# One expert layer's quads in another order, and the next layer's first loads behind its last ones

## The chip, the cores and the metric

The kernel runs on one core of a Trainium2 chip. The core has TensorE (PE), VectorE (DVE), ScalarE (ACT), GpSimd (Pool) and SyncE (SP), each with its own instruction queue, and 16 DMA engines that move weights from HBM. The metric is the device time of one execution in microseconds (us); 2220.55 us is the median of three runs of the kernel before, which lie between 2219.17 and 2226.1.

## What is computed

The reference is a stack of four layers on 256 tokens of width 1024, all in float32. The layer that matters here is the second one's feed-forward: eight experts with hidden width 2816, two of them chosen for each token.

```
def moe_swiglu(u, router_w, w1, w3, w2):
    logits = (tokens @ router_w).astype(F32)
    top_vals, top_idx = lax.top_k(logits, TOP_K)
    gates = jax.nn.softmax(top_vals, axis=-1)
    ...
    def run_block(args):
        tok_idx, e = args
        xb = tokens[tok_idx]
        return (jax.nn.silu(xb @ w1[e]) * (xb @ w3[e])) @ w2[e]
    ...
    out = jnp.zeros((N, D), y.dtype).at[slot_tok].add(y)
```

Behind it comes the first layer of a second block, `z = x @ w_in_a[j]` and so on, whose weights are the chunks za2, za1, za0 (`w_in_a`) and woA0, woA1 (`w_out`).

## The kernel before

**Blocks, chunks, quads.** The hidden width of each expert is cut into 11 steps of 256 columns (`FSTEP`); an expert's step is a block, and there are 88. The tokens of an expert are padded to chunks of 32: the list [3, 3, 3, 3, 3, 2, 2, 1] in `MOE1` gives the chunks of the expert at each of eight positions. Position 0 is always expert 0; which experts stand at positions 1 to 7 is found at run time by sorting (`order_experts`, L3003), written to `held` (L3023) and read by SP and Pool in `expert_at` (L622 to L630).

Four blocks form a quad, and there are 22. The last list of `MOE1` (L286), one entry per quad, says from which of two streams its four blocks come: 0 is the stream of positions 0 to 4 (three chunks each), 1 that of positions 5 to 7 (two, two and one chunk), 2 takes one block of the latter and three of the former. A quad of three-chunk blocks has 12 pieces of 32 tokens, worked in three rounds of four pieces, one piece for each 32-column part of PE's array. A quad of two-chunk blocks has two rounds.

**PE's order** is written out in `quad_segments` (L1538). A quad takes four segments (s = 0 to 3), each with a quarter of the contraction: `up_quarter` (L1415, matmuls of L1426) for each round, 16 matmuls of 128x512 per full round; then `down` (L1450, L1463) for one block of the quad before, 24 matmuls for a three-chunk block and 16 for a two-chunk one; then at most one job: a gather of token columns (L1370), the turn of a unit's places (L1475) or one scatter (L1485). The hidden block of each round is turned in place (L1437).

**The weights.** SP loads the up weights in `quad_loads` (L768): quarter s of a quad goes into ring slot s as soon as PE is through with quarter s of the quad before (semaphores `moe_quarter` and `moe_upped`, L774 and L776). A quarter is two loads of 1024 KB, and with two experts in a quad each is cut in two. Pool loads the down weights, 1024 KB a block, into four slots of `dreg` (L643): block i when the downs of block i - 4 are done (L639). The first four down blocks are loaded ahead of the layer.

**The end of the layer.** PE's last quad is followed by four downs (blocks 84 to 87), the turn of the last unit's places and four scatters. The ring slots are free for the next layer when the last round's ups are done: SP then issues za2, za1, za0 and woA0 into the four slots (`load`, L696 to L701), and woA1 when za2 has been used.

Of the kernel before, what the change touches and what calls it, by code (L numbers as in the profile page):

```python
# [40 lines left out]
RING = 4  # L41
# [149 lines left out]
class QuadMoe(Moe):  # L191
# [85 lines left out]
    def needs_parts(self, q):  # L277
# [5 lines left out]
U_FFN = TT * NSTEP  # L283
GATHERS1 = [[0], [1, 5], [2, 6, 7], [3, 4]]
MOE1 = QuadMoe("1", NSTEP, [3, 3, 3, 3, 3, 2, 2, 1], 1, [[0], [1], [2], [3], [4], [5, 6], [7]], [[0, 1, 2, 3, 4], [5, 6, 7]],
               [0, 0, 1, 0, 1, 0, 0, 1, 0, 2, 0, 1, 0, 0, 1, 0, 0, 1, 0, 0, 1, 1])  # L286
SIZES2 = [2, 2, 2, 1, 1, 2, 2, 3, 1, 2, 2, 2, 1, 1, 1, 1]
UNITS2 = [[0, 1], [2, 3, 4], [5, 6], [7], [9, 8], [10, 11], [12, 13, 14, 15]]
QUARTERS2 = [range(0, 5), range(5, 9), range(9, 14), range(14, 16)]
# [97 lines left out]
def two_blocks(nc, A, out):  # L387
# [3 lines left out]
    with ExitStack() as ctx:  # L391
# [5 lines left out]
        def sem(name):  # L397

            if name not in sems:
                sems[name] = ctx.enter_context(nc.semaphore(name))  # L400
            return sems[name]
# [208 lines left out]
        def spilled(eng, m):  # L610
            eng.wait_ge(sem("flag_ready"), 1 + MOES.index(m))
            return eng.value_load(flag[0:1, MOES.index(m):MOES.index(m) + 1], min_val=0, max_val=1)
# [32 lines left out]
        def unrolled(m):  # L645
            return 1 if m is MOE1 else m.steps

        def baton_bin(m):
            return 4 + 7 * m.steps + 2

        def baton_at(m, b, r, c, h):

            return b * (2 * baton_bin(m)) + r * baton_bin(m) + c * (7 * unrolled(m)) + (5 + 7 * h)
# [22 lines left out]
        def _(sp):  # L676
# [19 lines left out]
            def load(name):  # L696
                s, n = g_at[name]
                slot_free(s)
                w = 32 if name == "gates" else NCH
                sp.dma_start(ring[:, s, :, 0:w], wsrc[name]).then_inc(sem(f"chunk_in{s}"), 16)  # L700
                holder[s] = name  # L701
# [66 lines left out]
            def quad_loads(m, w1, w3):  # L768

                known = {}  # L770
                for q in range(m.quads):
                    for s in range(RING):
                        if q and s < 3:
                            sp.wait_ge(sem("moe_quarter"), m.before["quarter"] + 3 * (q - 1) + s + 1)  # L774
                        elif q:
                            sp.wait_ge(sem("moe_upped"), m.before["upped"] + m.quad_rounds[q - 1][-1] + 1)  # L776
                        else:
                            slot_free(s)
                        for i, w in enumerate((w1, w3)):
                            for p, lo, width, at in m.runs(q):  # L780
                                rows = w(expert_at(sp, m, known, p)).rearrange("(k p) n -> p k n", p=P)
                                sp.dma_start(quads[:, s, i, :, at:at + width], rows[:, 2 * s:2 * s + 2, lo:lo + width]).then_inc(  # L782
                                    sem(f"moe_up_in{s}"), 16)
                for s in range(RING):
                    holder[s] = ("moe_upped", m.before["upped"] + m.rounds)

            def second_loads(m, w1, w3, w2):

                with sp.If(spilled(sp, m) > 0):
                    with sp.Fori(0, m.experts) as b:  # L790
                        for r in range(2):
                            with sp.Fori(0, m.steps // unrolled(m)) as c:
                                for h in range(unrolled(m)):
                                    f = bass.ds(c * FSTEP, FSTEP) if m is MOE1 else slice(h * FSTEP, (h + 1) * FSTEP)
                                    sp.wait_ge(sem(f"baton{m.name}"), baton_at(m, b, r, c, h))
                                    for i, w in enumerate((w1, w3)):
                                        sp.dma_start(ring[:, 0, :, i * FSTEP:(i + 1) * FSTEP],
                                                     w(b, c).rearrange("(k p) n -> p k n", p=P)[:, :, f]).then_inc(
                                            sem(f"second_in{m.name}"), 16)
                                    sp.dma_start(dring[:, 0, :, :], w2(b, c)[f, :].rearrange("(j p) n -> p j n", p=P)).then_inc(  # L800
                                        sem(f"second_in{m.name}"), 16)
                    sp.wait_ge(sem(f"baton{m.name}"), 1 + 2 * m.experts * baton_bin(m))
# [11 lines left out]

            quad_loads(MOE1, lambda e: A["l1_moe_w1"][e], lambda e: A["l1_moe_w3"][e])
            second_loads(MOE1, lambda b, c: A["l1_moe_w1"][b], lambda b, c: A["l1_moe_w3"][b], lambda b, c: A["l1_moe_w2"][b])
            for n in ["za2", "za1", "za0", "woA0", "woA1"]:
                load(n)
            for l, m in ((0, MOEA), (1, MOEB)):
# [1583 lines left out]
        def _(dve):  # L2403
# [627 lines left out]
            def order_gates(m):  # L3031


                i = MOES.index(m)
                f, n, two, down, by_expert, fuller, each, holds, named, held_by = sorting(m)
                count, spare = sm[:, 352:352 + m.experts], sm[:, 336:336 + m.experts]
                _, spare_at = ranked[m]
                dve.tensor_copy(at_gates[:, :, 0:f], gates[:, :, 0:f])
                step(dve.tensor_tensor(each, held_by, by_expert(gates), ALU.mult))
                step(dve.tensor_reduce(at_gates[:, :, f:m.experts], each, axis=AX.X, op=ALU.add))  # L3040
                dve.tensor_copy(spare[:, 0:f], spare_at[:, 0:f])
                step(dve.tensor_tensor(fuller, holds.rearrange("p a e -> p e a"), two(spare_at[:, f:m.experts]), ALU.mult))
                step(dve.tensor_reduce(spare[:, f:], fuller, axis=AX.X, op=ALU.add))
                for t in range(TT):
                    dve.tensor_tensor(rest[:, t, 0:m.experts], place[:, t, 0:m.experts], spare, ALU.add)
                step(dve.tensor_tensor(count, count, spare, ALU.add))
                step(dve.reduce_max(sm[:, 300:301], count, axis=AX.X))
                step(dve.tensor_scalar(flag[:, i:i + 1], sm[:, 300:301], float(CAP), None, ALU.is_gt), "flag_ready")
# [282 lines left out]
```

## Time and profile before

| what | us |
|---|---|
| median of three runs | 2220.55 |
| the profiled execution | 2227.97 |
| its span, first to last instruction | 2226.3 |
| PE busy in the span | 2059.7 (93%) |

The profile is one execution. Busy time of an engine is not the same as being the bound: PE's matmuls are pipelined, and the share is a mean over stages with different limits. So the views to read are those by stretch of time and by wait. DMA share is the mean busy share of the 16 DMA engines, and a value a little above 1 means full.

### The profile page before, as it was taken

To read this page: it belongs to the slowest core of one execution; us is meant where nothing else is said; L and a number is where in the kernel's file an instruction comes from. 1 tells how busy PE (TensorE), PEld (TensorE's weight loads), DVE (VectorE), ACT (ScalarE), POOL (GpSimd) and SP (SyncE) were. 2 spreads that over 40 slices of the span, in tenths; PEclk is the share of its full clock that TensorE was granted. 3 is DMA by queue.
4 is the path that set the end of the run, shared out by engine and by line. 5 is a ranking of instruction groups with operands and counts; after the bars stand their busy time and mean duration, and the time that the engine had idled before them with its cause. 6 is when DMAs were issued, how large, how long until landed. Compare 5 with 4: busy or idle time off the path is not lost.

```text
span 2226.3 us, 29938 instructions
## 1 busy us (share of the span) xinstructions
PE 2059.7 (93%) x12404; PEld 1012.2 (45%) x12404; DVE 539.2 (24%) x1297; ACT 375.0 (17%) x870; POOL 114.6 (5%) x274
## 2 busy tenths in 40 slices
PE   7998999999999899999999999869799978979995
PEld 4574556777787443222222222235433326643331
DVE  2133572323248210000000001012411113231113
ACT  2112343000126321000101000012111002021110
POOL 2000001000000000000000000000000100000010
PEclk9999999999999999999999999979799999989997
DMA  9322439777441489999999999971699994089995
GB/s 362 104 92 98 152 109 341 269 275 248 176 151 39 185 310 364 412 407 398 406 401 411 409 398 412 413 286 38 264 399 422 421 404 167 24 361 423 422 402 219
DMA packets 192296, 645.29 MB, mean 290 GB/s; under 512 B 11651, under 2 KB 44891, under 8 KB 156315
## 3 DMA queue, kind: packets, MB, share of 16 engines
q1 hardware_dynamic: 165984, 472.02, 55.6%
q0 software_dynamic: 25552, 171.04, 18.9%
q8 instruction: 103, 1.69, 0.3%
q10 hardware_dynamic: 619, 0.23, 0.0%
q14 instruction: 38, 0.31, 0.0%
HBM read 642.20 MB, written 1.05 MB: 289 GB/s over the span
## 4 chain that ended last, share of the span: by engine, by line
PE 77%; DMA 10%; SPq 5%; DVE 4%; issue 2%; ACT 2%; DVEq 0%; ACTq 0%; POOLq 0%
PE bank L1426 13%; PE bank L993 12%; PE bank L1463 9%; PE bank L1004 9%; PE bank L1409 7%; PE bank L1331 7%; DMA ring<-in_l_moe_w 5%; SPq L782 4%; DMA ring<-in_w_up 4%; PE bank L1342 3%; PE bank L1382 3%; PE bank L1494 2%; PE bank L1649 2%; PE bank L1485 1%; PE bank L1370 1%
## 5 line engine op out<-in xcount | busy, mean ns | idle before, releaser
L1426 PE MATMUL bank<-ring,wide 128*32 128x512 f32 x3520 | 413.5, 600 | 24.5 <-DMA ring<-in_l_moe_w 22.9
L1463 PE MATMUL bank<-dreg,RB 128*32 128x512 f32 x2592 | 316.8, 608 | 7.9 <-DMA dreg<-in_l_moe_w 3.8
L1426 PEld LDWEIGHTS bank<-ring,wide 128*32 128x32 f32 x3520 | 108.3, 110 | 280.6 <-issue 249.4
L1409 PE MATMUL bank<-ring,wide 128*32 128x512 f32 x1408 | 175.9, 623 | 22.2 <-DMA ring<-in_w_up 20.8
L3077 DVE TENSOR_TENSOR H<-SG,bank 128x256 f32<-128x256 f32 x82 | 34.7, 423 | 660.0 <-ACT SG L2142 660.0
L1463 PEld LDWEIGHTS bank<-dreg,RB 128*32 128x32 f32 x2592 | 79.8, 111 | 193.0 <-issue 187.9
L1004 PE MATMUL bank<-wide,ring 128*128 128x256 f32 x704 | 154.7, 381 | 0.0
L1331 PE MATMUL bank<-wide,ring 128*128 128x256 f32 x704 | 153.7, 379 | 0.8 <-DVE MODX L2561 0.8
L1004 PEld LDWEIGHTS bank<-wide,ring 128*128 128x128 f32 x704 | 134.3, 191 | 18.4
L1331 PEld LDWEIGHTS bank<-wide,ring 128*128 128x128 f32 x704 | 133.2, 190 | 20.1 <-issue 1.4
L3104 DVE TENSOR_TENSOR TOK<-bank,TOK 128x512 f32<-128x512 f32 x84 | 57.9, 691 | 315.8 <-PE bank L1485 162.6
L993 PE MATMUL bank<-ring,wide 128*128 128x512 f32 x288 | 128.4, 601 | 0.2 <-ACT wide L1899 0.2
L2142 ACT ACTIVATE SG<-bank 128x256 f32<-128x256 f32 x82 | 31.4, 383 | 558.5 <-PE bank L1426 398.9
L993 PE MATMUL bank<-ring,T 128*128 128x512 f32 x256 | 111.3, 592 | 0.2 <-ACT T L1899 0.2
L1409 PEld LDWEIGHTS bank<-ring,wide 128*32 128x32 f32 x1408 | 45.9, 114 | 125.0 <-issue 121.3
L643 POOL DMA_DIRECT2D dreg<-in_l_moe_w x88 | 46.6, 530 | 809.1 <-PE bank L1463 644.5
L993 PEld LDWEIGHTS bank<-ring,wide 128*128 128x128 f32 x288 | 54.8, 193 | 64.9 <-issue 64.6
L1382 PE MATMUL bank<-arena,X 128*128 128x256 f32 (+1 forms) x256 | 72.9, 437 | 9.3 <-DVE arena L2983 9.3
L1382 PEld LDWEIGHTS bank<-arena,X 128*128 128x128 f32 x256 | 65.1, 335 | 28.0 <-issue 26.2
L993 PEld LDWEIGHTS bank<-ring,T 128*128 128x128 f32 x256 | 48.2, 190 | 58.8 <-issue 58.8
L2149 ACT ACTIVATE RB<-bank 128x256 f32<-128x256 f32 x82 | 31.5, 384 | 215.6 <-PE bank L1446 124.8
L643 POOL DMA_DIRECT2D dreg<-in_w_down x64 | 33.8, 529 | 624.4 <-PE bank L1463 362.0
(471 smaller groups left out, 1797.2 us busy)
## 6 DMA issues: line engine op xcount, KB each, us to landing
ring<-in_l_moe_w SPq DMA_DIRECT2D x120, 1024.0 KB, 16.4
dreg<-in_l_moe_w POOLq DMA_DIRECT2D x88, 1024.0 KB, 8.5
dreg<-in_w_down POOLq DMA_DIRECT2D x64, 1024.0 KB, 11.5
ring<-in_w_gate SPq DMA_DIRECT2D x56, 1024.0 KB, 11.5
ring<-in_w_up SPq DMA_DIRECT2D x56, 1024.0 KB, 16.1
ring<-in_l_mod_w SPq DMA_DIRECT2D x24, 2048.0 KB, 8.6
ring<-in_l_moe_w SPq DMA_DIRECT2D x40, 768.0 KB, 11.9
ring<-in_l_ffn_w SPq DMA_DIRECT2D x22, 1024.0 KB, 14.8
```

Of the source, the lines that this page charges most:

```text
L643: eng.dma_start(dring[:, s, :, :], w2(e)[f, :].rearrange("(p j) n -> p j n", p=P)).then_inc(sem(f"moe_down_in{s}"), 16)
L782: sp.dma_start(quads[:, s, i, :, at:at + width], rows[:, 2 * s:2 * s + 2, lo:lo + width]).then_inc(sem(f"moe_up_in{s}"), 16)
L993: m = pe.matmul(o[:, lo:lo + n], src[:, k, t * P:(t + 1) * P], w[:, k, 0:n], start=k == first, stop=k == last)
L1004: m = pe.matmul(o[:, i * T:(i + 1) * T], w[:, k, (2 * j + i) * P:(2 * j + i + 1) * P], src[:, k, :], start=k == 0, stop=k == KC - 1)
L1331: m = pe.matmul(banks[first + w][:, j * T:(j + 1) * T], ring[:, s, k, (2 * w + j) * P:(2 * w + j + 1) * P], T1[:, k, :], start=k == 0, sto ...
L1342: m = pe.matmul(banks[4 + 2 * t + n][:, :], hidden_cols[st % 2][:, j * T + t * P:j * T + (t + 1) * P], dring[:, s, j, n * NCH:(n + 1) * NC ...
L1382: i = pe.matmul(o[:, j * w:(j + 1) * w], src[:, t, :].rearrange("p (d k) -> p k d", k=KC)[:, k, :], PMQ[q % 2][:, t, 0:w], start=t == 0, s ...
L1409: mm = pe.matmul(banks[r % 2][32 * g:32 * g + 32, :].rearrange("p (w n) -> p w n", w=2), tokens_of(m.order[i][0], c, k), w, start=k == 0, ...
L1426: mm = pe.matmul(banks[r % 3][32 * g:32 * g + 32, :].rearrange("p (w n) -> p w n", w=2), tokens_of(m.order[i][0], c, k), quads[:, s, :, k ...
L1463: mm = pe.matmul(banks[4 + 2 * m.lane(m.unit(m.order[i][0])) + h][32 * g:32 * g + 32, :], HQ[:, r % 4, j, 32 * q:32 * q + 32], dring[:, i ...
L1494: pe.matmul(o[:, :], PTMs[u % 2][:, 2 * h + t, :], YS[:, h * NCH:(h + 1) * NCH], start=True, stop=True).then_inc(sem("moe_scattered"), 1)
L3104: dve.tensor_tensor(v, o[:, :], v, ALU.add).then_inc(sem("moe_added"), 1)
```

## The change

The list of quads in `MOE1` gets another order at places 1 to 7, counted from 0: 0, 1, 0, 1, 0, 0, 1 becomes 1, 1, 0, 0, 0, 1, 0. The number of quads of each stream and all places from 8 on stay. The jobs, which are given out by the blocks that are done, follow: the turn and the scatters of expert 0 come four segments later.

In SP's program, four waits are put between the loads of this layer and the chunk loads of the next: each of the last four down blocks (84 to 87) must have landed.

```
 MOE1 = QuadMoe("1", NSTEP, [3, 3, 3, 3, 3, 2, 2, 1], 1, [[0], [1], [2], [3], [4], [5, 6], [7]], [[0, 1, 2, 3, 4], [5, 6, 7]],
-               [0, 0, 1, 0, 1, 0, 0, 1, 0, 2, 0, 1, 0, 0, 1, 0, 0, 1, 0, 0, 1, 1])
+               [0, 1, 1, 0, 0, 0, 1, 0, 0, 2, 0, 1, 0, 0, 1, 0, 0, 1, 0, 0, 1, 1])
...
             second_loads(MOE1, lambda b, c: A["l1_moe_w1"][b], lambda b, c: A["l1_moe_w3"][b], lambda b, c: A["l1_moe_w2"][b])
+            for i in range(MOE1.blocks - RING, MOE1.blocks):
+                sp.wait_ge(sem(f"moe_down_in{i % RING}"), MOE1.before[f"down_in{i % RING}"] + 16 * (i // RING + 1))
             for n in ["za2", "za1", "za0", "woA0", "woA1"]:
                 load(n)
```

## Rows read from the trace of the kernel before

**Rows 1.** Busy us of each engine by stretch, PE clock, DMA share, GB/s; the layer.
```profile
core 0: us, PE busy (x) PEld busy (x) DVE busy (x) ACT busy (x) POOL busy (x), PEclk, DMA share, GB/s
790.00:820.00 30.00, 30.00 (x258) 12.23 (x254) 1.26 (x3) 7.74 (x17) 0.00 (x0) 1.00 0.77 282
820.00:870.00 50.00, 50.00 (x422) 19.06 (x418) 1.27 (x3) 7.21 (x18) 3.19 (x6) 1.00 0.88 330
870.00:1455.00 585.00, 565.12 (x4798) 163.79 (x4794) 41.03 (x87) 47.19 (x120) 40.19 (x76) 0.99 1.03 406
```
**Rows 2.** The same view, the start of the second quad.
```profile
820.00:824.00 4.00, 4.00 (x38) 1.67 (x31) 0.00 (x0) 0.00 (x0) 0.27 (x1) 1.00 0.26 67
```
**Rows 3.** PE in order of time (start us, us, instructions): second quad, segment starts.
```profile
824.57 5.36 PE L1426 MATMUL bank<-ring,wide 128*32 128x512 f32 x48
...
833.93 5.36 PE L1426 MATMUL bank<-ring,wide 128*32 128x512 f32 x48
```
**Rows 4.** PE in order of time: a segment of the third quad, two-chunk.
```profile
861.81 3.64 PE L1426 MATMUL bank<-ring,wide 128*32 128x512 f32 x32
865.26 2.76 PE L1463 MATMUL bank<-dreg,RB 128*32 128x512 f32 x24
867.95 1.57 PE L1370 MATMUL bank<-arena,XN 128*128 128x192 f32 x8
869.45 3.64 PE L1426 MATMUL bank<-ring,wide 128*32 128x512 f32 x32
```
**Rows 5.** PE in order of time: three-chunk segments behind a two- and a three-chunk quad.
```profile
891.01 5.33 PE L1426 MATMUL bank<-ring,wide 128*32 128x512 f32 x48
896.16 1.90 PE L1463 MATMUL bank<-dreg,RB 128*32 128x512 f32 x16
897.87 5.33 PE L1426 MATMUL bank<-ring,wide 128*32 128x512 f32 x48
...
980.37 5.33 PE L1426 MATMUL bank<-ring,wide 128*32 128x512 f32 x48
...
988.10 5.33 PE L1426 MATMUL bank<-ring,wide 128*32 128x512 f32 x48
```
**Rows 6.** PE in order of time: a hidden turn, a job turn, a scatter.
```profile
855.51 0.44 PE L1437 MATMUL bank<-ident,H 128*128 128x128 f32 x2
...
931.26 0.66 PE L1475 MATMUL bank<-ident,T 128*128 128x128 f32 x4
...
938.50 1.13 PE L1485 MATMUL bank<-T 128*128 128x512 f32 x2
```
**Rows 7.** PE in order of time: first matmuls of places 9, 10 and 11.
```profile
1063.41 1.92 PE L1426 MATMUL bank<-ring,wide 128*32 128x512 f32 x16
...
1099.39 1.92 PE L1426 MATMUL bank<-ring,wide 128*32 128x512 f32 x16
...
1133.36 1.90 PE L1426 MATMUL bank<-ring,wide 128*32 128x512 f32 x16
```
**Rows 8.** PE's waits in 960:1423 (us in total, times, longest us).
```profile
PE bank L1426 <- DMA ring<-in_l_moe_w: 7.6, 10, 1.6
```
**Rows 9.** DVE in order of time: the expert numbers are written.
```profile
780.67 0.17 DVE L3023 TENSOR_SCALAR held<-sm 128x7 int32<-128x7 f32 x1
```
**Rows 10.** SP's DMA issues in order of time, the next layer's first chunks.
```profile
1464.53 6.97 SPq L700 DMA_DIRECT2D ring<-in_w_in_a  x3
```
**Rows 11.** The chain that ended last, in order of time (start us, us, what).
```profile
1466.84 7.67 DMA dreg<-in_l_moe_w
...
1493.74 13.96 PE bank L1004 x64
```
**Rows 12.** Line L643, Pool's down loads: from issue to landing.
```profile
DMA to landing us min/median/max: 6.7/9.1/23.9
```
**Rows 13.** DMA issues (KB each, median us to landing): in the first quad, and za2.
```profile
ring<-in_l_moe_w SPq DMA_DIRECT2D x2, 1024.0 KB, 5.9
...
ring<-in_w_in_a SPq DMA_DIRECT2D x1, 2048.0 KB, 10.3
```

More of the change, by code:

```diff
@@ L285 @@
 MOE1 = QuadMoe("1", NSTEP, [3, 3, 3, 3, 3, 2, 2, 1], 1, [[0], [1], [2], [3], [4], [5, 6], [7]], [[0, 1, 2, 3, 4], [5, 6, 7]],
-               [0, 0, 1, 0, 1, 0, 0, 1, 0, 2, 0, 1, 0, 0, 1, 0, 0, 1, 0, 0, 1, 1])
+               [0, 1, 1, 0, 0, 0, 1, 0, 0, 2, 0, 1, 0, 0, 1, 0, 0, 1, 0, 0, 1, 1])
 SIZES2 = [2, 2, 2, 1, 1, 2, 2, 3, 1, 2, 2, 2, 1, 1, 1, 1]
@@ L816, in _ @@
             second_loads(MOE1, lambda b, c: A["l1_moe_w1"][b], lambda b, c: A["l1_moe_w3"][b], lambda b, c: A["l1_moe_w2"][b])
+            for i in range(MOE1.blocks - RING, MOE1.blocks):
+                sp.wait_ge(sem(f"moe_down_in{i % RING}"), MOE1.before[f"down_in{i % RING}"] + 16 * (i // RING + 1))
             for n in ["za2", "za1", "za0", "woA0", "woA1"]:
```

## The prediction

> **What bounds the kernel now.** I read the page first (its 40 slices), then the busy time and DMA rate of stretches inside the first expert layer, then PE's order of time there, PE's waits, and last the chain at the layer's end. Three stretches of it matter [rows 1]. From 870 to 1455 the DMA engines are full: share 1.03, 406 GB/s for 585 us. Before that they are not: 282 GB/s in 790:820, 330 GB/s in 820:870, with holes such as the 67 GB/s of 820:824 [rows 2], while PE is busy 100% in both. So early PE is the bound and the weight stream waits for slots; later the stream is the bound. Against 406 GB/s the stretch 820:870 loses (1 - 330/406) x 50 = 9.4 us of stream time. Whatever stream time is lost early and not won back is paid at the end, because the last two quads (one round each) only wait for weights.
>
> Why the holes are there: a quad brings 12 x 1024 KB = 12.58 MB, 31.0 us at 406 GB/s, 7.75 us per quarter. A segment of the second quad takes 9.36 us [rows 3]: 48 up matmuls (three rounds), 24 down matmuls and a gather. A segment frees one ring quarter and one down slot, so nothing more can be asked for until it is over. A two-chunk quad with the same downs and gather has 7.64 us per segment [rows 4], just below 7.75.
>
> **The change, first part: the order of quads.** As lists of two- (D) and three-chunk (T) quads, places 1 to 7 counted from 0, the order T D T D T T D becomes D D T T T D T. From place 8 on everything is as before, and the number of matmuls, DMAs and jobs is the same. I take the first quad as unchanged: its 282 GB/s stays, since no down slot is free and its ups and gathers are the same.
>
> Prices of a segment, start to start: T behind T 7.73, T behind D 6.86 [rows 5]; D behind T 7.64 - 1.50 for the gather = 6.14; D behind D 3.45 + 1.71 = 5.16 [rows 4, 5]. Per round there is a turn of the hidden block, 0.44; a job turn 0.66, a scatter 1.13 [rows 6]. So, in us of PE against 31.0 of the stream (surplus is what PE asks for faster than it can land):
> place 1 (D, four gathers) 30.6 + 0.9 = 31.5, the stream loses 0.5;
> place 2 (D behind D, three gathers) 20.6 + 4.5 + 0.9 = 26.0, surplus 5.0;
> place 3 (T behind D) 28.8, surplus 7.2;
> place 4 (T behind T) 32.2, surplus 6.0;
> place 5 (the same with one turn and one scatter) 34.0, surplus 3.0;
> place 6 (D behind T, three scatters) 28.9, surplus 5.1;
> place 7 (T behind D) 28.8, surplus 7.3;
> place 8 (now behind a T) 32.2, surplus 6.1;
> place 9, 36.0 by its rows of before, surplus 1.1;
> place 10, 34.0 [rows 7], short by 1.9: the stream stands still for about 1.9 us there.
> Place 1 also keeps a hole at its start. Before, 820:824 loses (1 - 67/406) x 4 = 3.3 us [rows 2]; the first quarter of the next quad is now freed 16 matmuls earlier, 16 x 3.45 / 32 = 1.7 us [rows 4], and the look-up of an expert number that SP does there moves one quad forward; I leave 1.0 (between 0 and 1.5). Sum: 9.4 - 0.5 - 1.0 - 1.9 = 6.0 us of stream time won.
>
> The other side of the same sum: PE can come to the last two quads earlier only by what it waited for weights until then, 7.6 us in 10 waits between 960 and 1423 [rows 8]. 6.0 stays under that. Bounds: 0 (the stream stands still later for all that it won) and 7.6. A loss is excluded by the order itself: from place 8 on nothing is different, PE has the same work behind it there, and it asks for each quarter no later than before.
>
> What is moved with it. Expert position 5 (a looked-up expert) is now loaded in place 1, so SP needs its number a quad earlier, when the first quarter of the first quad is through; DVE has written that number at 780.84 [rows 9], before that quad began, and PE needs the quarter only four segments later, so a microsecond more on SP costs nothing. The second gather group must be taken before place 1 instead of place 2: its last part is in the third segment of the first quad, one whole segment (48 up matmuls) ahead; nothing is queued behind that wait but PE itself. The results and scatters of the first expert come four segments later, both the eviction and the first down that needs its banks, so their distance stays.
>
> **Second part: SP's waits.** Four waits on the last four down blocks stand ahead of the next layer's chunk loads. Queued behind them on SP are five loads (za2, za1, za0, woA0, woA1); the first three were issued from 1464.53 on and took SP until 1471.50 [rows 10]; now all go at the landing of the last down block, 1466.84 + 7.67 = 1474.51 [rows 11]. What it gives: the last down load took 7.67 us from issue to landing with chunk loads on the same engines, and PE waited for it [rows 11]; the shortest of the 88 took 6.7 [rows 12], so 1.0 us. Bounds: 0, and 1.8 by the nearest load without company, a 1024 KB load of the SP queue in the first quad, 5.9 us [rows 13]. I take 1.0, the row of the same queue. What it costs: za2 took 10.3 us to land beside the down load [rows 13], so it lands at about 1473.5 + 10.3 = 1483.8, and PE reads it first at 1493.74 [rows 11], 1 us earlier now: 8.9 us of cover, the tail of scatters, adds and the norm. It costs nothing while that holds, and a microsecond for each that it lands past 1492.7. The later chunks load in 2.1 / 0.406 = 5.2 us each, while the first alone feeds 13.96 us of matmuls [rows 11].
> The Trainium skill (DMA: Bandwidth & Descriptors, Anatomy of one DMA — SWDGE (gpsimd) path) puts a load on that path at 2.0 us plus its bytes over 436 GB/s, an estimate of 4.4 us for this one. By that the last load would save 3.3 us and the whole 9.3, 2211.2 us; no load of the trace was as short, so the rows' 1.0 stays in the sum.
>
> **Sum.** 6.0 + 1.0 = 7.0 us. The profiled execution took 2227.97 us (span 2226.3 and 1.67 around it), so 2221.0 of it; the median of the runs, 7.4 us below the profiled one, gives 2220.55 - 7.0 = 2213.5 us.
>
> **Rivals.** (a) The stream runs dry later. Where it does better than 406 GB/s, say 412, a quad lands in 30.5 us, and the nine places from 2 to 10 lose 9 x 0.5 = 4.5 us of surplus: it stands still 6.4 us at place 10, the first part gives 1.5 and the time is 2218.0. For it: three T quads in a row, and the surplus above ends near zero. Against it: 406 is the mean of 585 us, and PE did wait 7.6 us for weights.
> (b) The 330 GB/s of 820:870 is a limit of the stream and not of the demand. Then PE waits in places 1 and 2 instead, the first part gives 0, and the time is 2219.6. Against it: a hole of 67 GB/s right behind a load that has landed is no limit of the stream.
> (c) The ceiling of the stream is lower than I read it: if it were about 358 GB/s, 820:870 would lose only 3.9 us, less 0.5 and 1.0 and with nothing run dry 2.4, with the second part 3.4, so 2217.2. The Trainium skill (DMA: Bandwidth & Descriptors, Where 436 GB/s comes from) says that HBM, at about 358 GB/s for a core, binds such loads. The trace's 406 GB/s speaks against it here.
> (d) Slower: the next layer's first chunk comes late. Place: PE's first read of za2. If the four chunk loads (8.4 MB) share the engines side by side instead of going one after another, za2 lands with the last: 8.4 / 0.406 = 20.7 us, 2.5 for the start (an estimate: 10.3 less 3.15 MB at 406 GB/s) and 1.75 MB of row loads that Pool issues in the meantime, 4.3 us; about 1473.5 + 27.5 = 1501.0, 8.3 us past 1492.7. It decides from a landing 19.2 us after the issue on, and the kernel is slower than before from 26.2 on. At this price the time is 2213.5 + 8.3 = 2221.8. Against it: 10.3 us for the first chunk beside the down load, with three more behind it.
>
> **How the numbers follow.** Chances: the forecast 0.62, (a) 0.20, (b) 0.08, (c) 0.02, (d) 0.08. About 0.3% (6.7 us, below 2213.9 or above 2227.2) is what a measurement can tell from no change. The forecast's own range goes from 2220.55 - 9.4 - 1.8 = 2209.4, should the cap by waits not hold, to about 2217; seven tenths of it lie below 2213.9, with a little of (a): faster 0.46. Slower by as much is half of (d) and what I can't name: 0.05. The rest is no change, 0.49. The range takes in (a) and (c): 2209.5 to 2218.5.
>
> **What would show it.** Right: 820:870 near 400 GB/s; segments of place 1 near 7.6 us instead of 9.36; fewer waits for ring weights than 7.6 us before the last two quads; the last down load near 6.7 us; PE reading za2 without a wait. Wrong: the holes come back between 1060 and 1135 (rival a), PE waits for weights before 900 (b), PE waits at za2 (d).

## The result, and the profile after

The changed kernel takes 2210.61 us (median of six runs, 2208.28 to 2212.82); the kernel before, run beside it, 2220.92. The ratio is 0.9947 with an interval of 0.9935 to 0.9960: 11.8 us of 2220.9 less, between 8.9 and 14.4 (the two medians alone differ by 10.3). The prediction said 7.0 us less and 2213.5. The profiled execution has a span of 2209.8 us, against 2226.3 before; that execution of the kernel before took 7.4 us more than the first median, 2220.55, so differences between the two profiles are read stretch by stretch and not as a whole.

The stretches of the layer after the change, in the columns of [rows 1]:

```profile
core 0: us, PE busy (x) PEld busy (x) DVE busy (x) ACT busy (x) POOL busy (x), PEclk, DMA share, GB/s
790.00:820.00 30.00, 30.00 (x258) 12.24 (x250) 1.27 (x3) 7.75 (x17) 0.00 (x0) 1.00 0.77 282
820.00:870.00 50.00, 50.00 (x416) 19.73 (x412) 1.27 (x3) 8.28 (x19) 3.72 (x7) 1.00 1.00 389
820.00:824.00 4.00, 4.00 (x36) 1.87 (x32) 0.00 (x0) 0.92 (x2) 0.55 (x1) 1.00 0.97 342
870.00:1440.00 570.00, 560.98 (x4784) 163.09 (x4776) 40.50 (x87) 46.24 (x117) 39.76 (x75) 0.99 1.03 405
1100.00:1140.00 40.00, 40.00 (x350) 11.60 (x346) 2.66 (x5) 2.22 (x6) 2.65 (x5) 1.00 1.00 390
```

The first quad is as it was. The hole of 67 GB/s at 820 [rows 2] is a stretch of 342, and 820:870 moves 389 GB/s in place of 330 [rows 1]: at 406 it now loses 50 x 17 / 406 = 2.1 us instead of 9.4, a gain of 7.3. A weak spot of 390 GB/s has come up at 1100:1140, worth 40 x 16 / 406 = 1.6 us. What is left, 5.7 us, is what the first part should bring.

PE in order of time, segment starts of place 1, and the first matmuls of place 20, the last quad but one:

```profile
822.81 3.64 PE L1428 MATMUL bank<-ring,wide 128*32 128x512 f32 x32
830.46 3.64 PE L1428 MATMUL bank<-ring,wide 128*32 128x512 f32 x32
...
1403.62 1.90 PE L1428 MATMUL bank<-ring,wide 128*32 128x512 f32 x16
```

A segment of place 1 takes 7.65 us in place of 9.36 [rows 3]. Place 20 begins at 1403.62, where the kernel before had this row:

```profile
1411.07 1.90 PE L1426 MATMUL bank<-ring,wide 128*32 128x512 f32 x16
```

PE's waits for up weights in 780:1423, 7.6 us in ten before [rows 8], are down to 1.9 in two:

```profile
PE bank L1428 <- DMA ring<-in_l_moe_w: 1.9, 2, 1.3
```

The end of the layer, first the chain that ended last (start us, us, what), then SP's issues:

```profile
1457.38 5.08 DMA dreg<-in_l_moe_w
1462.47 0.04 issue
1462.51 1.11 PE bank L1465 x8
...
1465.36 1.11 PE bank L1487 x3
1466.49 2.48 DVE TOK L3106 x4
...
1475.94 3.67 PE bank L1075 x16
1479.62 13.98 PE bank L1006 x64
```

```profile
1462.64 4.67 SPq L700 DMA_DIRECT2D ring<-in_w_in_a  x3
1467.36 26.64 SPq L700 DMA_DIRECT2D ring<-in_w_out  x2
```

The last down load takes 5.08 us in place of 7.67 [rows 11], and SP begins the next layer's chunks at 1462.64, at its landing. PE still goes from the transposes of the norm into za2 with no wait. That much was forecast, but not the size of the load, and not this: the last down and the scatter behind it run nearly twice as fast. In order of time, with PE's idle time ahead of a row in brackets, the kernel before and then the changed one:

```profile
1474.56 1.94 PE L1463 MATMUL bank<-dreg,RB 128*32 128x512 f32 x8 [3.78 <-DMA dreg<-in_l_moe_w]
...
1478.32 3.87 PE L1485 MATMUL bank<-T 64*128 64x512 f32 x8 [0.78 <-ACT T L2156]
...
1493.65 6.71 PE L1004 MATMUL bank<-wide,ring 128*128 128x256 f32 x30
```

```profile
1462.51 1.06 PE L1465 MATMUL bank<-dreg,RB 128*32 128x512 f32 x8 [1.18 <-DMA dreg<-in_l_moe_w]
...
1465.36 2.08 PE L1487 MATMUL bank<-T 64*128 64x512 f32 x8 [1.20 <-ACT T L2158]
...
1479.41 14.19 PE L1006 MATMUL bank<-wide,ring 128*128 128x256 f32 x64
```

The same eight matmuls take 1.06 us and not 1.94, the scatter 2.08 and not 3.87, and from the start of the last down to the first matmul on za2 it is 16.9 us and not 19.1. The stretch that holds the two, before and after, shows the granted clock (the third column from the right): 0.50, the lower of the two levels, against 1.00.

```profile
1474.00:1482.00 8.00, 6.67 (x20) 2.45 (x20) 1.29 (x2) 1.61 (x3) 0.00 (x0) 0.50 1.05 388
```

```profile
1462.50:1467.50 5.00, 3.73 (x20) 1.62 (x20) 1.00 (x2) 1.58 (x3) 0.00 (x0) 1.00 0.69 241
```

### The profile page after: what moved, and what is told of

It reads as the page before. It is cut to its first block, busy times and chain, and to the rows that moved or that the text cites. A ratio compares the mean times of both kernels' runs of the same rounds, so it can differ in the third digit from the quotient of the medians.

```text
span 2209.8 us, 29940 instructions
## 1 busy us (share of the span) xinstructions
PE 2051.5 (93%) x12404; PEld 1012.2 (46%) x12404; DVE 538.7 (24%) x1297; ACT 375.5 (17%) x870; POOL 115.0 (5%) x274
## 4 chain that ended last, share of the span: by engine, by line
PE 79%; DMA 9%; SPq 4%; DVE 4%; issue 2%; ACT 2%; DVEq 0%; ACTq 0%; POOLq 0%
PE bank L1428 16%; PE bank L995 12%; PE bank L1465 10%; PE bank L1006 9%; PE bank L1333 7%; PE bank L1411 6%; DMA ring<-in_w_up 6%; PE bank L1344 3%; SPq L782 3%; PE bank L1384 3%; DMA ring<-in_l_moe_w 2%; PE bank L1496 2%; PE bank L1651 2%; PE bank L1372 1%; PE bank L1075 1%
## 5 line engine op out<-in xcount | busy, mean ns | idle before, releaser
L643 POOL DMA_DIRECT2D dreg<-in_l_moe_w x88 | 46.8, 532 | 799.7 <-PE bank L1465 635.0
L1384 PEld LDWEIGHTS bank<-arena,X 128*128 128x128 f32 x256 | 64.6, 335 | 27.5 <-issue 26.2
L643 POOL DMA_DIRECT2D dreg<-in_w_down x64 | 33.8, 529 | 622.1 <-PE bank L1465 362.0
## 6 DMA issues: line engine op xcount, KB each, us to landing
ring<-in_l_ffn_w SPq DMA_DIRECT2D x22, 1024.0 KB, 14.4
```

Source lines behind the costliest of these rows:

```text
L643: eng.dma_start(dring[:, s, :, :], w2(e)[f, :].rearrange("(p j) n -> p j n", p=P)).then_inc(sem(f"moe_down_in{s}"), 16)
L1384: i = pe.matmul(o[:, j * w:(j + 1) * w], src[:, t, :].rearrange("p (d k) -> p k d", k=KC)[:, k, :], PMQ[q % 2][:, t, 0:w], start=t == 0, s ...
```

## The experiments

Three questions were open: how much each part brings; whether the second part's gain is the load alone or the load and the clock behind it; and what in the order of quads the first part lives on. Each ratio is against runs of the kernel before on the same chip (medians of 2221.8 to 2222.6 us), and us from a ratio are worked out at 2222; the differences of the medians themselves lie up to 2 us from them and inside their intervals.

### Each part alone, both, and neither

The order of quads alone leaves out the four waits of the diff; the waits alone leave the list of quads as it was.

The order alone:

> The new order of quads alone, no waits on SP. If each part has its own gain (order: the early hole of the weight stream, 7.3 us in 820:870 of the two profiles, and what follows from it; waits: the shorter last down load and the faster tail behind it, 14.1 - 9.5 = 4.7 us), this is 6 to 9.5 us faster than before, 820:870 moves about 390 GB/s, and the last down load takes 7 us or more again. If the order gives everything (the last quarters land in another sequence, and the tail is shorter by that alone), it is as fast as the whole change, 10 to 12 us, and the last down load takes about 5 us without any wait. If the forecast's sum was right for this part, 6 us.

The waits alone:

> SP's four waits alone, quads in the old order. If the waits shorten the last down load and thereby PE's idle time ahead of the tail, the load takes about 5.1 us instead of 7.67, the last downs and the scatters run at the granted clock 1.00 instead of 0.50, and the kernel is 3 to 5 us faster. If only the load's length counts (1.0 by the forecast, 2.6 by the two profiles), 1 to 2.6 us. If the tail was shorter by the order alone, 0, with a load of 7 us or more.

Both, the changed kernel once more:

> The whole change again, beside its two parts on the same chip. If the parts are additive, its gain is the sum of the two within 1.5 us, 10 to 12 us. If one hides the other, it is no faster than the better of them.

And the kernel before once more:

> The kernel before, for a second profile of it. If the first profile is typical, the last ring quarter lands about 1461 us after the start and the last down load takes 7 to 8 us; the first profile's execution lay 7 us above the median, so if that excess lay inside the first expert layer, the last quarter lands 3 to 7 us earlier here, and the 12.9 us between the two profiles there shrink to 6 to 10.

| kernel | median us | ratio (interval) | us less | 820:870 GB/s | last down load us | last down to za2 us |
|---|---|---|---|---|---|---|
| before again (one run) | 2222.11 | | | 336 | 9.68 | 19.3 |
| order alone | 2215.33 | 0.9969 (0.9957 to 0.9981) | 6.9 | 393 | 9.43 | 19.3 |
| waits alone | 2214.75 | 0.9974 (0.9963 to 0.9985) | 5.8 | 338 | 5.09 | 16.9 |
| both | 2208.55 | 0.9946 (0.9932 to 0.9959) | 12.0 | 388 | 5.19 | 16.8 |

The parts add up: 6.9 + 5.8 = 12.7 against 12.0. The order brought 6.9 where 6.0 was forecast, well inside its interval. The waits brought nearly six times the 1.0. The row of place 20 shows that the two act in different places: 1409.82 in the kernel before again and 1409.76 with the waits alone, 1404.11 with the order alone and 1404.57 with both. Over all profiles here it lies at 1407.44 to 1411.07 in the five with the list of before and at 1402.90 to 1404.57 in the five with the new list, 5.5 us apart in the means. The second profile of the kernel before also shows where the first was slow: the last up weights landed at 1454.63 in place of 1460.78.

The last down load in the chain of the kernel before again, and with the waits alone:

```profile
1464.06 9.68 DMA dreg<-in_l_moe_w
```

```profile
1463.65 5.09 DMA dreg<-in_l_moe_w
```

and PE behind it, in the same two kernels:

```profile
1473.78 1.94 PE L1463 MATMUL bank<-dreg,RB 128*32 128x512 f32 x8 [5.78 <-DMA dreg<-in_l_moe_w]
...
1493.05 7.16 PE L1004 MATMUL bank<-wide,ring 128*128 128x256 f32 x32
```

```profile
1468.78 1.06 PE L1465 MATMUL bank<-dreg,RB 128*32 128x512 f32 x8 [1.19 <-DMA dreg<-in_l_moe_w]
...
1485.68 14.14 PE L1006 MATMUL bank<-wide,ring 128*128 128x256 f32 x64
```

The load is 4.6 us shorter, the stretch behind it 2.4, together 7.0, within the 5.8 (3.3 to 8.2) of the timed runs. The load of 7.67 us, on which the prediction's difference was built, was a short one. In the seven profiles without the waits (the transposes and lists below among them) it takes 7.67, 8.03, 8.80, 9.03, 9.43, 9.44 and 9.68 us, 8.9 in the mean; the two shortest are those in which SP had issued the chunks 2.2 to 2.3 us ahead of it (1464.53 and 1466.84 in the kernel before), in the other five it was 1.5. In the seven profiles with the waits it takes 5.03 to 5.30 us, 5.2 in the mean.

### The clock behind the last wait

Dummy transposes in the kernel before, ahead of the last down, keep PE at work while it waits for the weights, and change no load:

```
                         elif s == 0:
                             turn_in_place(m.rounds - 1)
+                        if g == 4 * m.quads + 3:
+                            for _ in range(24):      # 44 in the second kernel
+                                pe.transpose(banks[2][:, 0:P], ident[:, :], ident[:, :])
                         if q:
                             down([g - 4])
```

With 24:

> The kernel before with 24 transposes of the identity, whose results nobody reads, put on PE ahead of the last down, where PE waits for that down's weights (3.8 to 5.8 us). They fill most of that wait and change nothing else. Theory: some 2.3 us of the second part's gain are the granted clock, 0.50 in the last down and the scatter behind PE's wait and 1.00 where the wait is short; then the last down takes about 1.1 us in place of 1.94, the scatter 2.1 in place of 3.87, and the time falls by 1.5 to 2.5 us. Rival: the clock falls for another reason (both matmul groups stay at 0.50) and the time stays, or rises by as much as the transposes overrun the wait, up to 2 us.

Measured: ratio 1.0000 (0.9991 to 1.0009). The expected gain did not come. PE in order of time:

```profile
1465.56 2.84 PE L1559 MATMUL bank<-ident 128*128 128x128 f32 x24
1471.17 1.94 PE L1463 MATMUL bank<-dreg,RB 128*32 128x512 f32 x8 [2.77 <-DMA dreg<-in_l_moe_w]
...
1474.93 3.87 PE L1485 MATMUL bank<-T 64*128 64x512 f32 x8 [0.78 <-ACT T L2159]
```

The transposes filled only half of the wait, and PE still stood for 2.77 us; the last down and the scatter were as slow as before. That left both readings open, so the wait was filled further:

> The kernel before with 44 instead of 24 transposes of the identity, whose results nobody reads, ahead of the last down. With 24 of them (2.84 us) PE still stood 2.8 us ahead of the last down, and that down and the scatter behind it stayed at 0.50 of the clock; 44 take about 5.2 us and leave a wait as short as the changed kernel's, 1.2 us or less. Theory: then the last down takes 1.1 in place of 1.94 us and the scatter 2.1 in place of 3.87, and the time falls by 1.5 to 2.5 us against the kernel before, less what the transposes overrun. Rival: the clock is low there for another reason than the wait; both stay at 0.50 and the time stays or rises by up to 2 us.

Measured: ratio 0.9989 (0.9980 to 0.9998), 2.4 us less (0.4 to 4.4). PE in order of time:

```profile
1465.96 5.02 PE L1559 MATMUL bank<-ident 128*128 128x128 f32 x44
1471.15 1.07 PE L1463 MATMUL bank<-dreg,RB 128*32 128x512 f32 x8 [0.17 <-DMA dreg<-in_l_moe_w]
...
1474.01 2.08 PE L1485 MATMUL bank<-T 64*128 64x512 f32 x8 [1.20 <-ACT T L2159]
...
1487.89 12.31 PE L1004 MATMUL bank<-wide,ring 128*128 128x256 f32 x56
```

The load took 9.03 us here, as long as ever without the waits; yet the last down runs in 1.07 us and the scatter in 2.08, and from the last down to za2 it is 16.7 us, as in the changed kernel. So some 2.4 us of the second part are no transfer at all: they are the granted clock behind a wait of PE, and they come with a short wait, whether the load is faster or idle work fills it.

### How late the next layer's chunks may begin

Rival (d) was that za2 comes too late. Two kernels put one more wait ahead of the chunk loads of the changed kernel:

```
                 sp.wait_ge(sem(f"moe_down_in{i % RING}"), MOE1.before[f"down_in{i % RING}"] + 16 * (i // RING + 1))
+            sp.wait_ge(sem("moe_added"), MOE1.before["added"] + 4 * MOE1.units)   # second kernel: sem("x_updated"), 4
             for n in ["za2", "za1", "za0", "woA0", "woA1"]:
```

> The changed kernel with one more wait ahead of the next layer's chunk loads: SP also waits until the last scatter has been added (about 1469 us in the changed kernel's profile, where the first chunk was issued at 1462.64). It asks how much cover za2 has. My theory: the chunk lands 11.3 us after its issue or sooner, so it is there at about 1480, PE's first read is at 1479.41, and the time is the same within 1 us. Rival (d), the chunks share the engines and za2 lands with the last of them: 6.4 us more are then paid in full, and PE shows a wait of 6 us at za2.

> The changed kernel with a later wait ahead of the next layer's chunk loads: SP waits until the rows of the last expert are in x (about 1477 us, some 14 us later than in the changed kernel). My theory: the chunk lands 7 to 11 us after that, 1484 to 1488, PE waits 5 to 9 us at za2, the following chunks come at the rate of the stream, which is faster than PE's 14 us for a chunk, so the time is 5 to 9 us longer than the changed kernel's. If the first chunk has no price here (other work sets the end), the time stays. It gives the point from which rival (d) decides.

The first: ratio 0.9947 (0.9931 to 0.9962), as the changed kernel. SP's issue, and PE's first matmul on za2, which has no wait ahead of it:

```profile
1467.40 4.27 SPq L700 DMA_DIRECT2D ring<-in_w_in_a  x3
```

```profile
1477.65 14.66 PE L1007 MATMUL bank<-wide,ring 128*128 128x256 f32 x64
```

za2 was there 10.25 us after its issue at the latest, while the changed kernel leaves it 16.8 us (1462.64 to 1479.41), so at least 6.5 us of cover are to spare. (By the traces' DMA records it landed 7.8 us after its issue here and 8.2 in the changed kernel.) The price of rival (d), a landing 27.5 us after the issue because the chunks share the engines, is excluded by it.

The second: ratio 1.0015 (1.0005 to 1.0025), 15.1 us longer than the changed kernel by the difference of the ratios. PE:

```profile
1489.93 16.94 PE L1007 MATMUL bank<-wide,ring 128*128 128x256 f32 x64 [10.99 <-DMA ring<-in_w_in_a]
```

The chunk, issued at 1476.81 among Pool's loads for the same layer, took 13.08 us by the chain, and PE waited 10.99. The expected 5 to 9 us missed by that, and by a second item: the first chunk's matmuls took 16.94 us and not 14.19, behind the longest wait of the stretch (granted clock 0.71 in 1490:1500, 1.00 in 1480:1490 of the changed kernel). The two make 13.7 of the 15.1 us. So rival (d) is a real cost; counted from the last down, it starts somewhere between 6.5 and 14.7 us behind the changed kernel's issue.

### Which places the order lives on

Three other lists for places 0 to 7, and one that swaps places 10 and 11 (1 is a two-chunk quad, 0 a three-chunk one):

```
before          [0, 0, 1, 0, 1, 0, 0, 1, 0, 2, 0, 1, 0, ...
after           [0, 1, 1, 0, 0, 0, 1, 0, 0, 2, 0, 1, 0, ...
f3, no waits    [0, 0, 1, 1, 0, 0, 0, 1, 0, 2, 0, 1, 0, ...
f4, no waits    [0, 1, 0, 0, 1, 0, 0, 1, 0, 2, 0, 1, 0, ...
g2, with waits  [0, 1, 1, 1, 0, 0, 0, 0, 0, 2, 0, 1, 0, ...
h2, with waits  [0, 1, 1, 0, 0, 0, 1, 0, 0, 2, 1, 0, 0, ...
```

> The kernel before, without the new waits, with its two-chunk quads in places 2 and 3 in place of 2 and 4 (T T D D T T T D): the D quads stand next to each other as in the change, but place 1 keeps its three chunks. My theory: what counts is that the stream stands still early, in the first T places, and this stays as it was: 820:870 near 335 GB/s and the time within 1.5 us of the kernel before. Rival: the gain is of two D quads in a row, and the time falls by about 6 us.

> The kernel before, without the new waits, with one two-chunk quad in place 1 and the next left in place 4 (T D T T D T T D). My theory, by the same bookkeeping as for the whole order: place 1's hole goes, the one behind place 2 does in part, so about 4 of the 6.5 us come: 820:870 near 370 GB/s and a time 3 to 5 us below the kernel before. Rival: the hole only moves by a place and the time stays. Second rival: place 1 alone gives all of it, 6 to 7 us.

> The changed kernel, waits included, with its third two-chunk quad brought forward as well, from place 6 to 3 (T D D D T T T T). My theory: the changed kernel already loses little in 820:870 (389 GB/s against 406), so a third one can give back at most 50 us x (406 - 389) / 406 = 2.1 us, and four three-chunk quads in a row use up the surplus of the stream sooner, with a hole near places 5 to 8; the time is that of the changed kernel within 2 us. Rival: slower by 3 us or more, since the stream runs dry where four T quads stand in a row.

> The changed kernel with the two-chunk quad of place 11 brought forward to place 10, where the changed kernel's stream has its last soft spot (about 388 GB/s from 1100 to 1140, 1.6 us at 406). My theory: the stream keeps 400 GB/s there and the time falls by 1 to 1.6 us, just what this many runs can tell. Rival: PE catches up with the stream in place 10 and waits there, and the time stays or rises.

Two neighbours that are not early (f3): ratio 1.0002 (0.9993 to 1.0011). One two-chunk quad early (f4): 0.9984 (0.9975 to 0.9993), 3.6 us less. Their stretch 820:870 and PE's waits for up weights in 780:1423, first f3's, then f4's:

```profile
820.00:870.00 50.00, 50.00 (x418) 19.01 (x414) 1.27 (x3) 7.70 (x18) 3.19 (x6) 1.00 0.91 348
```

```profile
PE bank L1426 <- DMA ring<-in_l_moe_w: 8.6, 7, 2.1
```

```profile
820.00:870.00 50.00, 50.00 (x424) 19.09 (x420) 0.85 (x2) 6.98 (x16) 3.19 (x6) 1.00 0.98 374
```

```profile
PE bank L1426 <- DMA ring<-in_l_moe_w: 5.9, 8, 1.7
```

Rate and gain go together: 348 GB/s and nothing, 374 and 3.6 us, 393 and 6.9 us. Profiles with the list of before spread from 330 to 352 here, so f3's 348 is no change. Of f4's better stretch about 2 us go back behind it (395 GB/s in 870:960, against 405 in the changed kernel), and its place 20 begins at 1408.88, within the spread of the list of before; its half step rests on the timed runs. What counts is that the stream of weights doesn't stand still in 820:870. That the two stand next to each other brings nothing.

Three early ones (g2): ratio 0.9979 (0.9970 to 0.9988), so 7.1 us slower than the changed kernel, with its waits in place. My expectation of "within 2 us" fell, and the rival held. Its stretches:

```profile
870.00:960.00 90.00, 85.05 (x750) 24.70 (x752) 3.64 (x9) 6.44 (x18) 6.37 (x12) 0.98 1.03 405
1050.00:1140.00 90.00, 90.00 (x762) 26.27 (x758) 7.33 (x15) 8.24 (x21) 5.31 (x10) 1.00 0.98 379
```

First PE catches up with the stream and waits 4.95 us for weights in 870:960, which is idle time that the changed kernel doesn't have there; the stream itself loses nothing by it (405 GB/s in both). Then, behind five three-chunk quads in a row, the stream stands still again: 379 GB/s, a loss of 90 x 27 / 406 = 6.0 us against 1.6 in the changed kernel (399 in the same stretch). With 960:1050 (395 against 403, 1.8 us) it loses 6.2 us more than in the changed kernel, and place 20 begins at 1409.83, as in the kernel before. The two-chunk quad that was taken from place 6 is missing there.

The swap of places 10 and 11 (h2) did to the stream what it should, 409 GB/s in 1100:1140 in place of 390, but the time is 0.9951 (0.9937 to 0.9965), not to be told from the changed kernel's 0.9946 and 0.9947. The rival, a wait of PE in place 10, isn't in the trace: up to place 20 PE waits 2.3 us for up weights, all at 1330, against 1.9. (Its waits in 780:1423 are 6.6, but 4.3 of them lie at 1421, in the last two quads; the kernel that holds the chunks until the last scatter, with the changed kernel's list, has one of 3.5 there.) Place 20 begins at 1403.56, where the changed kernel has 1403.62, so what the stream won at 1100:1140 didn't bring PE there any earlier; why not stays open. No kernel here is measurably faster than the changed one.

## Why the prediction was right in its first part and wrong in its second

**What bounds the kernel.** Right. The stream of weights sets the pace of this layer, and what it loses early isn't won back: the gain in 820:870 came out at the end of the layer. With the order alone place 20 began 5.7 us earlier than in the kernel before again and PE's first matmul on za2 6.3 (1493.05 and 1486.80), and the time fell by 6.9 (4.2 to 9.6).

**First part, 6.0 us.** Right in its mechanism and its size. Of its three deductions, the two in place 1, 0.5 and 1.0, stand against the 2.1 us that 820:870 still loses (342 GB/s in 820:824), and the stream does lose again near place 10, 1.6 us where 1.9 was reckoned. The cap by PE's waits held too: 5.7 us of the 7.6 went. The same bookkeeping gave the half step (f4) and the null (f3), and failed where a third quad was moved (g2): there I had looked at what the stream could still win, 2.1 us, and put no price on PE catching up with it nor on the hole that I expected later.

**Second part, 1.0 us.** This step failed: the term "7.67 to 6.7" was mis-sized at both ends, and a term is missing. The lower end, the shortest of 88 loads [rows 12], was that of the last block but one, issued at 1456.77: it had the end of the up weights beside it, which landed at 1460.78 (282 GB/s in 1456.8:1460.8, then 70). In the kernel before again the load of that block took 6.0. With the chunks held back the last one took 5.0 to 5.3. The sentence with the Trainium skill's price (DMA: Bandwidth & Descriptors, Anatomy of one DMA — SWDGE (gpsimd) path) gave 4.4, an estimate; the trace's 5.08 lies 0.7 above it, and 1.6 below the row that I took. The upper end came from one execution, where the mean of seven is 8.9. So the load is worth 8.9 - 5.2 = 3.7 us, beyond my bound of 1.8, which I had taken from a load of another queue. The missing term is the clock: 2.4 us (0.4 to 4.4), shown by the 44 transposes. It stood in the trace of before, in the last down's 1.94 us and the scatter's 3.87; I took the tail behind the last load as fixed. Load and clock are 3.7 + 2.4 = 6.1 us against 5.8 (3.3 to 8.2) measured.

**Cover of za2.** Right: no wait, and at least 6.5 us to spare; 8.9 were reckoned. The time from issue to first read is 16.8 us where 19.2 was reckoned, since the tail runs 2.4 us faster, and by the trace the landing came after 8.2 us in place of 10.3.

**The rivals.** (a) A dry stream near place 10 costs 1.6 us, not 6.4; the stream ran at 405 in 870:1440 and not at 412. (b) 330 GB/s was no limit: the same stretch moves 389. (c) A ceiling of 358 GB/s falls with the same row and with 405 over 870:1440. (d) fell with the kernel that held the chunks back until the last scatter and lost nothing.

**The chances.** I held no change (0.49) a little more likely than faster (0.46), because 7.0 us lay just at the bound. The measured gain of 0.53% is clear of it. It was the mis-sized second part that put the forecast there. That 2210.61 lies inside the stated range is luck in part: its lower end supposed 9.4 us from the order, with the cap by waits broken, and 1.8 from the load, and the parts brought 6.9 and 5.8.

## What to carry to other kernels

Price a load that you free from company by what it does alone, and take its price with company from more than one execution: here 5.2 against 7.7 to 9.7 us, where the one profile said 7.67 and the shortest of 88 said 6.7. When a change shortens a wait of PE, look at the granted clock of what runs behind it: that work may be at half speed in the trace before, and be cheaper afterwards though nobody touched it. Early holes in a stream that sets the pace are worth their whole length, but only as far as the consumer doesn't catch up; count both sides before a further item is brought forward.

## What the runs showed of the hardware

Two things that I hadn't expected. Behind waits of PE of 2.77, 3.78, 4.90, 5.53 and 5.78 us ahead of the last down, the down (1.94 us) and the scatter (3.87) ran at the lower granted clock; behind 0.17 and 1.12 to 1.39 us both ran at the full one. In one profile (f4) the down ran at full speed behind a wait of 4.14 us and the scatter, 2.85 us later, at half:

```profile
1471.52 1.06 PE L1463 MATMUL bank<-dreg,RB 128*32 128x512 f32 x8 [4.14 <-DMA dreg<-in_l_moe_w]
...
1474.37 3.88 PE L1485 MATMUL bank<-T 64*128 64x512 f32 x8 [0.94 <-ACT T L2156]
```

So the length of one wait doesn't settle alone which of the matmuls behind it are slow. The Trainium skill (TensorE: Matmul & The Clock Gate, Part 1: The HAM clock gate) says that the array's clock is gated to half or to full by how busy PE has been of late; the granted clock here agrees, with 0.50 and 1.00 in these stretches.

And a single 1024 KB load of Pool's queue that is issued 1.5 to 2.3 us behind the first of three 2048 KB loads of SP's took 7.7 to 9.7 us, against 5.0 to 5.3 without them. The packets of the two queues show where the time goes. In the kernel before it was issued at 1466.84, and until 1470.5 only SP's queue moved packets, 1.49 MB with the engines full (105%); from 1470.8 to 1474.5 both queues moved, 0.95 MB of Pool's and 0.50 of SP's. In the changed kernel, with its issue at 1457.38, Pool's queue moved 0.98 MB alone in 1458.9:1462.5. So here the load waited for about 1.5 MB of the chunks, not for all 6.3 MB (15.5 us at 406 GB/s), and then shared the engines: its first packets came 3.7 us after the issue in place of 1.6, which is 2.1 of the 2.6 us between the two profiles.
